# Q in four column quarters, a halved last norm, and a later wait for a bias table in an attention and mixture-of-experts block

**Profile.** One profiled execution on the slowest core, in us unless ns is written; L12 is line 12 of the kernel. 1 busy time (PEld: TensorE's weight loads), 2 busy tenths in 40 slices (PEclk: granted clock), 3 DMA queues, 4 the chain that ended last, 5 costly groups with the idle time before them and its releaser, 6 DMA issues.

```text
span 1215.0 us, 23283 instructions
## 1 busy us (share of the span) xinstructions
PE 1016.9 (84%) x9242; PEld 430.4 (35%) x9242; DVE 273.2 (22%) x691; ACT 250.7 (21%) x489; POOL 67.5 (6%) x96
## 2 busy tenths in 40 slices
PE   6999998989966699999868866888997789877775
PEld 3877654544311144434212312222332124211111
DVE  1478465252100011112101100111111011100002
ACT  2531255222211022222211211111221112111111
POOL 0112036310000000000000000000000000000000
PEclk9999999989977899999978977888999889877767
DMA  9996773789999955999999999999999999999995
GB/s 342 398 377 221 169 297 116 281 322 421 421 421 420 420 239 233 422 421 421 421 420 421 421 422 421 422 420 421 421 421 420 421 421 392 421 420 422 421 420 216
DMA packets 75918, 454.61 MB, mean 374 GB/s; under 512 B 8996, under 2 KB 11044, under 8 KB 26600
## 3 DMA queue, kind: packets, MB, share of 16 engines
q1 hardware_dynamic: 70680, 435.11, 88.1%
q0 software_dynamic: 5168, 18.48, 4.2%
HBM read 452.51 MB, written 1.05 MB: 373 GB/s over the span
## 4 chain that ended last, share of the span: by engine, by line
DMA 57%; PE 33%; DVE 3%; SPq 2%; ACT 2%; issue 1%; POOL 1%; DVEq 0%; ACTq 0%; POOLq 0%
DMA warena<-in_w_gu 22%; PE psum L860 13%; DMA parena<-in_w_down 9%; DMA parena<-in_w_gu 8%; DMA work<-in_w_down 7%; DMA warena<-in_w_down 7%; PE psum L893 6%; PE psum L665 3%; DMA h<-in_w_ada 2%; PE psum L808 1%; DMA warena<-in_w_qkv 1%; PE psum L794 1%; PE psum L637 1%; PE psum L682 1%; PE psum L753 1%
## 5 line engine op out<-in xcount | busy, mean ns | idle before, releaser
L860 PE MATMUL psum<-warena,work 128*32 128x512 f32 x1776 | 260.1, 703 | 70.2 <-DMA warena<-in_w_gu 70.2
L860 PE MATMUL psum<-parena,work 128*32 128x512 f32 x984 | 143.4, 692 | 34.5 <-DMA parena<-in_w_gu 34.5
L1424 DVE TENSOR_SCALAR work<-psum 128x256 f32<-128x256 f32 x47 | 20.0, 425 | 659.2 <-PE psum L860 659.2
L860 PEld LDWEIGHTS psum<-warena,work 128*32 128x32 f32 x1776 | 53.3, 118 | 247.8 <-DMA warena<-in_w_gu 150.6
L893 PE MATMUL psum<-warena,work 128*32 128x256 f32 x1600 | 102.1, 383 | 23.8 <-DMA warena<-in_w_down 16.7
L1106 ACT ACTIVATE work<-work 128x256 f32<-128x256 f32 x47 | 19.6, 416 | 496.4 <-DVE work L1424 496.4
L893 PE MATMUL psum<-parena,work 128*32 128x256 f32 x1008 | 67.3, 397 | 15.0 <-DMA parena<-in_w_down 10.8
L860 PEld LDWEIGHTS psum<-parena,work 128*32 128x32 f32 x984 | 29.1, 116 | 134.9 <-DMA parena<-in_w_gu 78.6
L893 PEld LDWEIGHTS psum<-warena,work 128*32 128x32 f32 x1600 | 44.5, 109 | 66.5 <-DMA warena<-in_w_down 25.2
L808 PE MATMUL psum<-work 32*128 32x256 f32 x768 | 62.3, 444 | 0.6 <-ACT work L1115 0.6
L1106 ACT ACT_TABLE_LOAD x47 | 60.3, 1283 | 1.4 <-issue 0.5
(11 more groups left out here) (215 smaller groups left out, 1058.2 us busy)
## 6 DMA issues: line engine op xcount, KB each, us to landing
warena<-in_w_gu SPq DMA_DIRECT2D x144, 1024.0 KB, 26.7
parena<-in_w_gu SPq DMA_DIRECT2D x89, 1024.0 KB, 26.5
warena<-in_w_down SPq DMA_DIRECT2D x76, 1024.0 KB, 25.9
parena<-in_w_down SPq DMA_DIRECT2D x39, 1024.0 KB, 26.9
work<-in_w_gu SPq DMA_DIRECT2D x23, 1024.0 KB, 26.9
work<-in_w_down SPq DMA_DIRECT2D x13, 1024.0 KB, 26.8
warena<-in_w_ada SPq DMA_DIRECT2D x16, 512.0 KB, 12.0
warena<-in_w_qkv SPq DMA_DIRECT2D x4, 2048.0 KB, 32.2
```

The lines of the kernel that those rows point to most:

```text
L860: mm = pe.matmul(gate_up[part_rows(q)], xgT[:, k % PC, k // PC, :], gate_and_up(unit[k], q), start=False, stop=(k == KC - 1))
L1424: dve.tensor_scalar(gate_sb, psum[:, GATE_UP, 0:PW], LIMIT, None, ALU.min).then_inc(swiglu, 1)
```

**Timings so far.**

- time, median of 3: 1215.38 us (1215.27 to 1216.29)
- the profiled execution's own time: 1216.81 us
- its span: 1215.0 us
- PE busy: 1016.9 us (84%)
- DVE busy: 273.2 us (22%)
- ACT busy: 250.7 us (21%)
- POOL busy: 67.5 us (6%)
- DMA moved: 454.61 MB, mean 374 GB/s
- chain that ended last, by engine: DMA 57%, PE 33%, DVE 3%, ACT 2%

**Reference program.**

```python
def modulate(h, shift, scale):
    return h * (1 + scale) + shift

sh1, sc1, g1, sh2, sc2, g2 = split(silu(c) @ w_ada + b_ada, 6)       # context: the same from c_ctx
h  = modulate(rms_norm(x, norm_g[0]), sh1, sc1)                      # 256 x 1024
hc = modulate(rms_norm(ctx, norm_g[0]), csh1, csc1)                  # 256 x 1024
q, k, v = split(h @ w_qkv, 3);  kc, vc = split(hc @ w_qkv[:, D:], 2)
y = neighbourhood_attention(q, k, v, kc, vc, rpb) @ w_o
x = x + g1 * rms_norm(y, norm_g[1])

def clamped_swiglu_expert(xb, w_gu, b_gu, w_down, b_down):
    gu = xb @ w_gu + b_gu
    gate = minimum(gu[..., :F], 7.0)
    up = clip(gu[..., F:], -7.0, 7.0)
    return ((up + 1) * gate * sigmoid(gate * 1.702)) @ w_down + b_down

m = moe(modulate(rms_norm(x, norm_g[2]), sh2, sc2))                  # 32 experts, 4 of them for each token
out = x + g2 * rms_norm(m, norm_g[3])
```

**Modification.**

- The first 2,048 columns of w_ada arrive in four quarters (256 shift and 256 scale columns each), two row chunks to a DMA of 512 KB, laid out by the host. Q's chunks 0 to 7 are taken up two by quarter; tokens 4 to 7 and the context are turned in between. Twelve zero matmuls stand ahead of the first quarter.
- K's first block writes PSUM banks 0, 1, 4, 5 and waits for the split tokens, not for Q's groups to be taken out.
- ScalarE makes the high parts of steps 1 and 2 before it takes Q out; VectorE's low parts are placed earlier in the ring; TensorE's sums come after steps 3, 6, 9, 12 in place of 2, 5, 8, 11; the ring's first load waits for K's first block.
- The wait for the down-projection's bias table moves from ahead of the expert loops to behind the first expert's gate and up matmuls.
- In the last expert four small matmuls stand behind each of six weight units.
- The last norm works on halves of 512 columns: ScalarE squares one half while VectorE multiplies the other by g2; one fused operation then scales and adds x, and each half is stored by itself.

```diff
-        SUM_AFTER = (2, 5, 8, 11)
+        SUM_AFTER = (3, 6, 9, 12)
-        SPLITS_AT = {(0, 4): (1,), (0, 6): (2,), (0, 7): (3,), (1, 2): (4,), (1, 5): (5,), (1, 7): (6,),
-                     (2, 2): (7,), (2, 5): (8,), (2, 7): (9,), (3, 1): (10,), (3, 3): (11,), (3, 6): (12,)}
+        SPLITS_AT = {(0, 0): (1,), (0, 2): (2,), (0, 4): (3,), (0, 7): (4,), (1, 0): (5,), (1, 2): (6,), (1, 5): (7,),
+                     (2, 0): (8,), (2, 3): (9,), (2, 6): (10,), (3, 0): (11,), (3, 2): (12,), (3, 5): (13,)}
+        TOKENS_AT = {(0, 0): (2, 3), (0, 3): (4, 5), (0, 5): (6, 7)}
...
+        def kv_bank(blk, j):
+            return (0, 1, 4, 5)[j] if blk == 0 else j
...
# SyncE
-            for h in range(2):
-                for k in range(KC):
-                    sp.dma_start(ada_slot[h][k], w_ada0[:, k, :, h * BANK:(h + 1) * BANK]).then_inc(ada_in[h][k], 16)
-                if h == 1:
+            for h in range(QUARTERS):
+                for i in range(KC // 2):
+                    sp.dma_start(ada_pair[h][i], w_ada_first[h, i]).then_inc(ada_in[h][i], 16)
+                if h == QUARTERS - 1:
                     sp.dma_start(ctx_sb[:], ctx[0].rearrange("(t p) n -> p t n", p=P)).then_inc(ctx_in, 16)
-                for k in range(4 * h, 4 * h + 4):
+                for k in range(2 * h, 2 * h + 2):
                     sp.dma_start(wq_sb[:, k, :], wq[:, k, 0:D]).then_inc(wq_in[k], 16)
...
-                sp.wait_ge(ada_used, KC * (1 + b // 2))
+                sp.wait_ge(ada_used, KC * (b + 1))
...
# GpSimd, before the ring's first load
                     pool.wait_ge(xn_ready, TA)
+                    pool.wait_ge(kv_in[0], 16)
...
# TensorE
+            def ada_part(h, chunks):
+                for k in chunks:
+                    if k % 2 == 0:
+                        pe.wait_ge(ada_in[h][k // 2], 16)
+                    for b in range(4):
+                        at = k % 2 * BANK + b * P
+                        mm = pe.matmul(psum[32 * b:32 * (b + 1), 4, h * P:(h + 1) * P], silu[:, k, :],
+                                       ada_pair[h][k // 2][:, at:at + P], start=(k == 0), stop=(k == KC - 1))
+                    mm.then_inc(ada_used, 1)
...
+            for b in 3 * (6, 7, 2, 3):
+                zero_bank(b)
+            ada_part(0, range(KC))
+            for k in range(4):
+                turn_tokens(0, k)
             turn_ada(0)
+            q_part(0, range(8))
+            for h in range(1, QUARTERS):
+                ada_part(h, range(KC))
+                q_part(2 * h - 1, range(4))
+                turn_ada(h)
+                q_part(2 * h - 1, range(4, 8))
+                q_part(2 * h, range(4))
+                if h == 1:
+                    for k in range(4, KC):
+                        turn_tokens(0, k)
+                if h == QUARTERS - 1:
+                    for k in range(4):
+                        turn_tokens(1, k)
+                q_part(2 * h, range(4, 8))
             for k in range(4, KC):
                 turn_tokens(1, k)
             q_part(7, range(8))
...
             def ada_sum(cb):
                 pe.wait_ge(ada_step, (KC + 1) * (cb + 1))
+                if cb == 0:
+                    pe.wait_ge(proj_sb, 4)
...
-                            pe.wait_ge(proj_sb, (4, 4, 6, 8)[j])
+                            pe.wait_ge(hT_hi_ready, 1)
...
             pe.wait_ge(bgu_step, 6)
-            pe.wait_ge(bdown_in, 16 * PARTS)
...
                         mm.then_inc(units_used if k < KC - 1 else gu_ps, 1)
+                        if last and 1 <= k < KC - 1:
+                            if k == 1:
+                                pe.wait_ge(y_ready, g + 1)
+                            for i in range(4):
+                                pe.matmul(psum[:, YB, PW:PW + P], ident[:], ident[:], start=True, stop=True)
+                    if e == 0:
+                        pe.wait_ge(bdown_in, 16 * PARTS)
                     pe.wait_ge(y_ready, g + 1)
...
# ScalarE
             for k in range(KC):
                 act.copy(hT_hi_r[:, k, :], hT[:, k, :]).then_inc(hT_hi_ready, 1)
+                if k == 3:
+                    split_high(1)
+            split_high(2)
             for n in range(8):
                 take_group(n)
-            for s in range(1, 4):
-                split_high(s)
+            split_high(3)
...
             for t in range(TT):
-                act.wait_ge(squares, TA + 4 * TT + t)
-                act.activation(h2[:, t, :].rearrange("p (q n) -> p q n", q=PARTS), moe_acc(t), ACT.Square,
-                               accum_out=ss[:, 8 + t:9 + t]).then_inc(squares, 1)
-            deviation(7, 8, 10)
+                for h in range(2):
+                    n = 2 * t + h
+                    if n:
+                        act.wait_ge(fin_step, n)
+                        act.wait_ge(squares, TA + 4 * TT + n)
+                    act.activation(halved(work[:, PW:PW + D], h), moe_half(t, h), ACT.Square, scale=D ** -0.5,
+                                   accum_out=ss[:, 8 + n:9 + n]).then_inc(squares, 1)
+                    if n == 2:
+                        deviation(7, 8, 9)
+            deviation(8, 9, 10)
...
# VectorE
-            inverse_deviation(7, TA + 4 * TT + TT, 8, 10)
-            for t in range(TT):
-                dve.scalar_tensor_tensor(out=h2[:, t, :].rearrange("p (q n) -> p q n", q=PARTS), in0=moe_acc(t),
-                                         scalar=rstd[:, 8 + t:9 + t],
-                                         in1=g2_row[:].rearrange("p (q n) -> p q n", q=PARTS), op0=ALU.mult,
-                                         op1=ALU.mult).then_inc(fin_step, 1)
-                dve.wait_ge(fin_step, t + 1)
-                dve.tensor_tensor(h2[:, t, :], h2[:, t, :], x_sb[:, t, :], ALU.add).then_inc(fin_ready, 1)
+            dve.wait_ge(comb_ps, 1)
+            scaled_by_g2(0, 1)
+            scaled_by_g2(0, 0)
+            mean_square(0)
+            scaled_by_g2(1, 1)
+            scaled_by_g2(1, 0)
+            inverse(0)
+            mean_square(1)
+            for h in (1, 0):
+                finish(0, h)
+            inverse(1)
+            for h in (1, 0):
+                finish(1, h)
```

More of the change, by code:

```diff
@@ L58, with build @@
 PAIRS = HEADS // 2
-def build(nc, x, c_cols, ctx, w_ada, b_ada_cols, b_ada, norm_cols, norm_g, w_qkv, w_o, rpb,
+QUARTERS = KC // 2
+def build(nc, x, c_cols, ctx, w_ada_first, w_ada, b_ada_cols, b_ada, norm_cols, norm_g, w_qkv, w_o, rpb,
           w_router, b_router, w_gu, b_gu, w_down, b_down, out):
@@ L87, in build @@
         dn0 = KC * UNIT
-        ada_slot = [[warena[:, (KC * h + k) * D:(KC * h + k + 1) * D].rearrange("p (s n) -> p s n", s=2)
-                     for k in range(KC)] for h in range(2)]
+        ada_pair = [[warena[:, (KC * h + 2 * i) * BANK:(KC * h + 2 * i + 2) * BANK] for i in range(KC // 2)]
+                    for h in range(QUARTERS)]
         q_words = KC * BANK
@@ L114, in shift_at @@
         def shift_at(k, v):
-            return ada[:, k // 4 * KC + k % 4, v:v + 1]
+            return ada[:, k // 2 * 4 + k % 2, v:v + 1]
         def turned_at(v, k):
-            bank = ((2, 3), (0, 1))[k // 4][k % 2] if v == 0 else ((0, 1), (4, 5))[k // 4][k % 2]
+            bank = (0, 1)[k % 2] if v == 0 else ((0, 1), (4, 5))[k // 4][k % 2]
             at = k // 2 % 2 * SEQ
@@ L222, in build @@
             sem(n) for n in ("x_in", "ctx_in", "consts_in", "tables_in", "rows_in", "wo_in", "out_done"))
-        ada_in = [[sem(f"ada_in{h}_{k}") for k in range(KC)] for h in range(2)]
+        ada_in = [[sem(f"ada_in{h}_{i}") for i in range(KC // 2)] for h in range(QUARTERS)]
         wq_in = [sem(f"wq_in{k}") for k in range(KC)]
@@ L283, in moe_acc, with moe_half, halved @@
             return psum[:, COMB:COMB + PARTS, t * PW:(t + 1) * PW]
+        def moe_half(t, h):
+            return psum[:, COMB + 2 * h:COMB + 2 * h + 2, t * PW:(t + 1) * PW]
+        def halved(ap, h):
+            return ap[:, h * BANK:(h + 1) * BANK].rearrange("p (q n) -> p q n", q=2)
         def unit_at(start, u):
@@ L404, in _ @@
             for t in range(TT):
-                sp.wait_ge(fin_ready, t + 1)
-                sp.dma_start(out[0, t * P:(t + 1) * P, :], h2[:, t, :]).then_inc(out_done, 16)
-            sp.wait_ge(out_done, 16 * TT)
+                for i, h in enumerate((1, 0)):
+                    sp.wait_ge(fin_ready, 2 * t + i + 1)
+                    sp.dma_start(out[0, t * P:(t + 1) * P, h * BANK:(h + 1) * BANK],
+                                 h2[:, t, h * BANK:(h + 1) * BANK]).then_inc(out_done, 16)
+            sp.wait_ge(out_done, 16 * 2 * TT)
         @block.gpsimd
@@ L446, in _ @@
                     pool.wait_ge(ada_step, (KC + 1) * (last // KC) + last % KC + 1)
-                pool.dma_start(ring[i % RING], w_ada[0, k * P:(k + 1) * P, (2 + cb) * D:(3 + cb) * D]) \
+                pool.dma_start(ring[i % RING], w_ada[0, k * P:(k + 1) * P, cb * D:(cb + 1) * D]) \
```

(79 more changed lines are left out.)

36 lines of the change are left out of this document (removed).

**Predicted.** One TensorE chain bounds the kernel to about 258 us, then weights streaming at 420 GB/s, with one stretch on TensorE. Gains 0.5 + 3 + 2 + 2 = 7.5 us take 1215.4 to 1208.0 us, range 1204.5 to 1212.0.

**After the run.** New time over old: 0.9926, so faster.

The changed kernel took 1206.6 us (1205.0 to 1209.2, four executions), the kernel before 1215.8 us beside it. The ratio is 0.9926, 95% interval 0.9907 to 0.9945: 9.0 us less, between 6.7 and 11.3 us. The execution that the profiler recorded was the slowest of the four (1209.2 us), so its span is only 7.5 us under that of before.

What follows compares the result with a forecast made beforehand.

Steps and rivals of the forecast that it cites:

- The forecast's way to the other side: K and V: short matmuls and the ring's later start put K back 5 us, sums wait again, giving 1217.9 us.
- Step 1: Q: quarters start matmuls some 5 us sooner, but waits and added work leave a gain of about 0.5 us.
- Step 2: K and V: TensorE loses about 3 us to sums before VectorE's ring is ready; one step later gains 3 us.
- Step 3: Bias table wait, 256 to 258 us: TensorE wins about 5 us, DMA queue lost only about 2; gain 2 us.
- Step 4: Last norm, 1204.0 to 1211.9 us: overlapped and fused halves in place of whole rows end about 2 us sooner.

Runs made afterwards that it cites:

- the kernel of the first part alone: Kernel before with the K and V part and Q in quarters, old bias-table wait and old last norm: 1211.4 us, ratio 0.9961.

**Why the prediction held, and where its steps missed.**

The forecast was 1208.0 us, 7.5 us less, in a range from 1204.5 to 1212.0 us. Measured were 1206.6 us and 9.0 us less (6.7 to 11.3 us). The sum held, but its first two steps were sized wrongly, in opposite directions; that they nearly cancel in it is luck. The forecast's way to the other side (K 5 us later, nothing gained in K and V, 1217.9 us) did not come; its 1217.9 us is only 2.5 us over the kernel before, which the terms named there don't add up to.

**The main cause of the gain is that K and V start 3.4 us sooner, 53.1 instead of 56.5 us, and this takes two parts of the change together.** Q's quarters let TensorE end Q 3.2 us sooner, and K's first block, in PSUM banks of its own, no longer waits until ScalarE has taken Q out. With the quarters alone, TensorE waited 3.20 us for ScalarE, K started at 56.6 us and the kernel took 0.2 us less than before (1.5 less to 1.0 more). With the part on K and V alone it took 1.5 us less (3.2 less to 0.4 more). With both it took 4.7 us less (3.2 to 6.3 us). Putting Q back in halves in the changed kernel lost 4.0 of its 9.0 us (about 3.1 us either way). About half of the gain lies here. K's earlier start is not all of it: with the part on K and V alone, where K started 0.2 us sooner, attention came 3.6 us sooner in the trace taken, and in the changed kernel with Q in halves, the same program up to there, 1.3 us. The edits of that part (K's banks, later sums, the order of splitting, the ring's start) were not timed one by one.

**Step 1, Q gives 0.5 us: missed.** The prediction had Q start some 5 us sooner and held that a wait for the next quarter and the work added inside Q would eat all but 0.5 us of it. Q started 6.95 us sooner (15.18 instead of 22.13 us), which is 2 us of the error. What came into Q was one wait of 0.95 us for the second quarter, turning four more chunks of tokens, 1.04 us, and three quarters of w_ada at 1.95 us in place of one half at 3.9 us, some 2 us. These are 4.0 us together and leave 3 us, with two zero matmuls of 0.6 us that stood inside Q before and now run ahead of it 3.5 us; K started 3.4 us sooner. So the work and waits inside Q cost 3.5 us, where the forecast had about 4.5 us. The short matmuls cost nothing by themselves. These rows are a quarter of w_ada in the changed kernel and half of one half in the kernel before, the same columns in all:

```profile
29.96 1.95 PE L535 MATMUL psum<-warena,work 128*32 128x128 f32 x64
```

```profile
29.67 1.93 PE L512 MATMUL psum<-warena,work 128*32 128x256 f32 x32
```

The Trainium skill ("TensorE: Matmul & The Clock Gate", section "Wait — 56ns, not 53.3ns?") gives the distance of back-to-back matmuls at full clock as the columns over 2.4 GHz and about 2.5 ns. Its proportion to columns agrees with these two rows. By its fixed part 32 more matmuls would cost 0.08 us (an estimate), and the rows differ by 0.02 us. Its level for 128 columns, 55.6 ns, is not that of these matmuls on weights 32 columns wide, 30 ns each. The prediction also didn't see that the gain hung on K's banks; it put the K start down to TensorE alone.

**Step 2, the waits for the ring's sums give 3 us: missed.** From K's start to attention's the changed kernel took 1.1 us less than the kernel before (attention started 4.5 us sooner, 154.04 instead of 158.58 us, of which 3.4 us are K's earlier start). Over all traces that distance is 100.9 to 102.1 us with the old order (three kernels) and 98.7 to 101.7 us with the new one (five kernels), means 101.7 and 100.2 us: 1.5 us. The step read too much into the rows: TensorE lost some 3 us there before, but only 2.1 us of them to the sums, and these did not go. Its waits from 60 to 160 us in the kernel before:

```profile
PE psum L591 <- DVE work L1223: 2.1, 2, 1.7
PE psum L665 <- DVE w_lo_r L1180: 0.5, 1, 0.5
PE psum L665 <- issue: 0.5, 1, 0.5
```

In the changed kernel it waited 2.2 us for the sums and the two other waits were gone. The ring is a second chain of nearly the same length, loads and VectorE's adding, and it did not start sooner when K did (its first load was issued at 47.8 us, before at 43.7 us). Whether the sums wait because TensorE now arrives sooner is not shown. With the K and V part alone there was no such wait, but with Q in halves in the changed kernel, the same program up to there, it was 2.7 us. So steps 1 and 2 came to 3.5 us in the forecast and to 4.7 us (3.2 to 6.3 us) in the run of both.

**Step 3, the bias wait gives 2 us though TensorE wins 5 us: the size held by the traces, by the time it is only not contradicted; the reason is shown in part.** With that wait alone moved, the kernel took 1.1 us less (2.6 less to 0.4 more). Counted from the start of attention, the first expert's gate and up part ended 5.4 us sooner. The long stretch, which starts only when the weights are there, began 1.9 us sooner. Over all traces that distance is 264.1 to 267.5 us with the old wait (four kernels) and 263.0 to 264.4 us with the new one (four kernels), means 265.9 and 263.7 us: 2.2 us. The reason given was the idle time of the DMA queue, and this agrees. These are the stretches of the kernel before (start:end and length, busy time of PE, PEld, DVE, ACT and POOL, granted clock, DMA share, GB/s):

```profile
258.00:260.00 2.00, 2.00 (x14) 0.55 (x14) 1.93 (x3) 0.00 (x0) 0.00 (x0) 0.50 0.95 381
260.00:262.00 2.00, 2.00 (x16) 0.56 (x12) 0.34 (x2) 0.00 (x0) 0.00 (x0) 0.50 0.70 188
262.00:264.00 2.00, 2.00 (x12) 0.38 (x8) 0.00 (x0) 0.00 (x0) 0.00 (x0) 0.51 0.90 377
264.00:266.00 2.00, 2.00 (x24) 0.58 (x20) 0.99 (x4) 0.00 (x0) 0.00 (x0) 1.00 0.81 246
266.00:268.00 2.00, 2.00 (x23) 0.35 (x12) 0.00 (x0) 0.00 (x0) 0.00 (x0) 1.00 0.97 406
```

Beside the 420 GB/s of the experts behind, the queue lost 2.4 us in these 10 us. With the wait moved alone it moved 369, 401, 410, 406 and 434 GB/s in the same part of the expert (254 to 264 us) and lost 0.4 us. That is an estimate of 2.0 us. But TensorE did not keep its 5.4 us either: behind the gate and up matmuls it met two waits for VectorE, 1.11 and 1.28 us, that were not there before, and at the down-projection it was 2.6 us sooner. So that some 2 us of 5 came through is shown; how the loss divides between the DMA queue and VectorE is not. Where the clock by chance did not fall behind the old wait (in the kernel with Q's quarters alone), the gate and up part ended 2.8 us sooner and the long stretch came only 1.0 us sooner.

The clock is part of it. Before, TensorE was busy for 0.11 of the 2 us ahead of the first expert, and the granted clock was 0.50 (1.2 of 2.4 GHz) in the stretches from 258 to 264 us. With the wait moved it was 1.00 during the gate and up matmuls in all four kernels, but in two of them it fell behind the waits for VectorE, to 0.51 to 0.64 from 266 to 270 us. The Trainium skill ("TensorE: Matmul & The Clock Gate", section "What's actually happening") says that an idle array is held at 1.2 GHz until activity releases it. The traces agree in direction, and show that it does not hit each time. Behind the old wait it fell in three of four kernels: the next 32 matmuls took 6.43 us behind 2.20 us of waiting and 3.61 us behind 2.26 us, and in the other two 6.27 us behind 2.68 us and 5.31 us behind 3.88 us.

**Step 4, the last norm gives 2 us: held.** From the first square to the end of the span it is 8.7 us with halves (three traces) and 11.0 us on whole rows (all five), 2.3 us less. The halved norm was not timed by itself. How soon the norm begins behind the matmuls on the last weights varies: 2.9 us in four kernels and 3.3 to 4.7 us in the others, 3.5 us in the changed kernel, where the last sums took 1.77 instead of 1.15 us. The small matmuls were expected to give nothing; without them the kernel took 1205.6 us, no slower than with them.

The parts add up: 4.7 us for Q with K and V, 1.1 us (by the time) to 2.2 us (by the traces) for the bias wait, 2.3 us for the norm, 8.1 to 9.2 us in all against 9.0 us measured. With intervals of 1.5 us and more either way on the first two, an agreement this close is partly chance. The parts also touch: in the kernel of the first part alone TensorE's wait for the bias table had grown from 2.20 to 3.88 us, so moving that wait may be worth more there, which no run timed by itself.

What stays open: why the ring's pace changes by some 2 us from one execution to the next. In the changed kernel it was one load, for which VectorE waited 2.38 us in one trace and 0.57 us in the other. The same program to this point reached attention at 154.04 and 152.47 us with quarters, and at 155.02 and 157.25 us with halves. No run isolated this, and it widens all intervals told here.

**What to carry to other kernels.**

When an engine is made to finish sooner, look in the trace for who else holds the next stage's buffers: 3.2 us of earlier Q were worth 0.2 us until K had banks of its own. Where two chains of nearly the same length meet, the wait between them says little about what moving the meeting point gives: 2.1 us of waiting were 2.2 us with the sums one step later. Behind a stage that streams weights, count the idle time of the DMA queue and not that of TensorE, and look for the next engine that TensorE will meet: 5.4 us at the end of a group of matmuls were 2.6 us behind VectorE's next step and some 2 us at the long stretch.

**What the runs showed of the hardware.**

Behind nearly the same idle time (2.20 and 2.26 us) the clock fell in one kernel and not in another (6.43 or 3.61 us for 32 matmuls), and in two kernels it fell behind two waits of only 1.1 and 1.3 us with 16 matmuls between them. Cutting a group of narrow matmuls (128 x 32 weights) to half the columns cost nothing beyond the columns, 1.95 us for 64 against 1.93 us for 32 of twice the width. In the same program a single load of the ring (512 KB) reached VectorE 1.8 us later in one execution than in another, and attention started 1.6 us later. In that stage this is as much as some parts of the change are worth.
